# State mixer's front: gate tiles copied off PSUM by VectorE, silu from the copy, totals and head transposes between k-steps

### What does this kernel compute?

```python
proj = h @ w_in                                # h (1280, 1024)
z = proj[..., :D_INNER]                        # gates, 2048 channels = 16 tiles of 128
xbc = proj[..., D_INNER:D_INNER + D_XBC]       # 3072 channels = 24 tiles
dt_raw = proj[..., D_INNER + D_XBC:]           # 2 directions x 32 heads
xbc = jax.nn.silu(centred_dwconv(xbc, conv_w, conv_b, n_seg))
dt = jax.nn.softplus(dt_raw + dt_bias)
dA = dt * -exp(a_log)
cs = cumsum(dA) within chunks of 128 tokens    # "sums"; their last value is "tot"
... scan over 10 chunks, both directions ...
y = y * jax.nn.silu(z)
return rmsnorm(y, norm_w) @ w_out
```

### What was edited?

VectorE copies z0 to z5 from PSUM to three float32 buffers `zraw` (placed where the convolution's buffers lie later), and ScalarE takes silu from there; TensorE's next tile into the same accumulator waits for the copy (`zc`) and not for the silu (`sz`). The chunk totals are multiplied between k-steps of z4 and no longer ahead of it, the head transposes between k-steps of the first convolution tile and no longer of z5. ScalarE takes silu of z2 before the sums are copied. The other ten gate tiles are as before.

```diff
--- before.py
+++ after.py
@@ -42,7 +42,7 @@
     "m1", "rt", "h1T", "m2h", "m2", "x",
     "cdft", "Ya", "Yv", "mid", "mida", "midz", "cosft", "cosa", "ldft", "fTa", "fTv", "fo", "fta",
     "dt_mm", "dtv", "dta", "cum", "cuma", "cumv", "tabv", "taba", "hl_tr", "hlT",
-    "zz", "sz", "pj", "tma", "cva", "cvv", "cvs", "tr", "tm", "cbm", "cbt",
+    "zz", "zc", "sz", "pj", "tma", "cva", "cvv", "cvs", "tr", "tm", "cbm", "cbt",
     "seg", "lt", "mt", "ydone", "Y", "dg", "hz", "hbf", "ob", "yo", "xw", "kc", "hb", "ho",
     "yg", "sqg", "sqg_mm", "gln", "gst", "gbc", "gcp", "st_x",
     "yn", "wo", "to", "outf",
@@ -169,6 +169,7 @@
         shin = alloc("shin", 128, F32)
         R1 = off[0]
 
+        zraw = [place("zraw%d" % q, R1 + q * T * 4, T, F32) for q in range(3)]
         xTt = [alloc("xTt%d" % q, T, BF16) for q in range(3)]
         BgT = [alloc("BgT%d" % q, T, BF16) for q in range(2)]
         cvb = [rstd, alloc("cv1", T, F32)]
@@ -700,7 +701,9 @@
                 def z(zt, between=None):
                     if zt % 2 == 0:
                         zw[0], zw[1] = weights(8, 256)
-                    if 2 <= zt < 6 or zt >= 8:
+                    if 2 <= zt < 6:
+                        pe.wait_ge(S["zc"], at("zc", j, zt - 2))
+                    elif zt >= 8:
                         pe.wait_ge(S["sz"], at("sz", j, zt - 2))
                     elif zt >= 6:
                         pe.wait_ge(S["cvv"], at("cvv", j, 22 + zt - 6, "n"))
@@ -710,18 +713,23 @@
                         release(zw[0], "zz", j, zt)
 
 
+                def chunk_sums(part, lhsT):
+                    for d in range(2):
+                        outv = PM[d][:, 0:320].rearrange("p (c h) -> p c h", c=10)
+                        if part:
+                            pe.wait_ge(S["cuma"], at("cuma", j, d))
+                        else:
+                            pe.wait_ge(S["dtv"], at("dtv", j, "dAl"))
+                        mm(outv, lhsT[d], dAh[:, :, d * 32:(d + 1) * 32], True, False)
+                        mm(outv, lhsT[d], dAl[:, :, d * 32:(d + 1) * 32], False, True).then_inc(
+                            S["cum"], tick("cum", j, d, part))
+
                 z(2)
-                for d in range(2):
-                    outv = PM[d][:, 0:320].rearrange("p (c h) -> p c h", c=10)
-                    pe.wait_ge(S["dtv"], at("dtv", j, "dAl"))
-                    mm(outv, tri[d], dAh[:, :, d * 32:(d + 1) * 32], True, False)
-                    mm(outv, tri[d], dAl[:, :, d * 32:(d + 1) * 32], False, True).then_inc(S["cum"], tick("cum", j, d, 0))
                 z(3)
-                for d in range(2):
-                    outv = PM[d][:, 0:320].rearrange("p (c h) -> p c h", c=10)
-                    pe.wait_ge(S["cuma"], at("cuma", j, d))
-                    mm(outv, ones_b, dAh[:, :, d * 32:(d + 1) * 32], True, False)
-                    mm(outv, ones_b, dAl[:, :, d * 32:(d + 1) * 32], False, True).then_inc(S["cum"], tick("cum", j, d, 1))
+                chunk_sums(0, tri)
+                z(4, lambda ki: chunk_sums(1, (ones_b, ones_b)) if ki == 4 else None)
+                z(5)
+
                 def heads(u):
 
                     w, (c0, n4) = u // 3, QUADS[u % 3]
@@ -739,12 +747,9 @@
                     if ki >= 2:
                         heads(ki - 2)
 
-                z(4)
-                z(5, heads_between)
-
                 def project(t, wide, col0):
                     if t < 2:
-                        pe.wait_ge(S["sz"], at("sz", j, 4 + t))
+                        pe.wait_ge(S["zc"], at("zc", j, 4 + t))
                     else:
                         pe.wait_ge(S["cvv"], at("cvv", j, t - 2, "n"))
 
@@ -752,6 +757,8 @@
                         ada(0, 8 + t, t % 2)
 
                     def between(ki):
+                        if t == 0:
+                            heads_between(ki)
                         if t >= 3:
                             to_tm_between(t - 3, ki)
 
@@ -1096,11 +1103,15 @@
                 normed(q, mods[i % 2], 0, (5, 10), (7, 13) if i else (4, 12))
 
                 def sz(zt):
-                    act.wait_ge(S["zz"], at("zz", j, zt))
+                    if zt < 6:
+                        act.wait_ge(S["zc"], at("zc", j, zt))
+                    else:
+                        act.wait_ge(S["zz"], at("zz", j, zt))
                     if zt >= 14:
 
                         act.wait_ge(S["hl_tr"], at("hl_tr", j, 5))
-                    act.activation(out=ygT[:, zt, :], in_=PA[zt % 2][:, 0:T], func=AF.Silu).then_inc(S["sz"], tick("sz", j, zt))
+                    act.activation(out=ygT[:, zt, :], in_=zraw[zt % 3] if zt < 6 else PA[zt % 2][:, 0:T],
+                                   func=AF.Silu).then_inc(S["sz"], tick("sz", j, zt))
 
                 if j:
                     act.wait_ge(S["st_x"], at("st_x", j))
@@ -1115,6 +1126,7 @@
                 copy(dAh, dA).then_inc(S["dta"], tick("dta", j, "dAh"))
                 sz(0)
                 sz(1)
+                sz(2)
                 for d in range(2):
                     act.wait_ge(S["cum"], at("cum", j, d, 0))
                     outv = PM[d][:, 0:320].rearrange("p (c h) -> p c h", c=10)
@@ -1122,7 +1134,6 @@
                 act.wait_ge(S["cuma"], at("cuma", j, 1))
                 act.activation(out=e_offk, in_=cs, func=AF.Exp).then_inc(S["taba"], tick("taba", j, "eoff"))
 
-                sz(2)
                 act.wait_ge(S["cumv"], at("cumv", j, 1))
                 act.activation(out=kcd, in_=tot, func=AF.Exp).then_inc(S["taba"], tick("taba", j, "kcd"))
                 act.wait_ge(S["tabv"], at("tabv", j, "t1"))
@@ -1143,6 +1154,8 @@
                     g, r = t // 6, t % 6
                     ct = (g * 4 + r, 16 + g, 20 + g)[0 if r < 4 else r - 3]
                     act.wait_ge(S["pj"], at("pj", j, t))
+                    if t == 1:
+                        act.wait_ge(S["sz"], at("sz", j, 5))
                     if t >= 2:
                         act.wait_ge(S["cvs"], at("cvs", j, t - 2))
                     act.activation(out=cvb[t % 2], in_=PA[t % 2][:, 0:T], func=AF.Identity, bias=convb[:, ct:ct + 1],
@@ -1456,6 +1469,14 @@
                 kfb = rows[:, RW_KF:RW_KF + 20].rearrange("p (d c) -> p d c", d=2).unsqueeze(3).to_broadcast([128, 2, 10, 32])
                 ncut = rows[:, RW_CUT:RW_CUT + 19]
                 normed(q, i, 0, 48, mlp_tail(i - 1), (5, 10))
+                def keep_z(zt):
+                    dve.wait_ge(S["zz"], at("zz", j, zt))
+                    if zt >= 3:
+                        dve.wait_ge(S["sz"], at("sz", j, zt - 3))
+                    dve.tensor_copy(out=zraw[zt % 3], in_=PA[zt % 2][:, 0:T]).then_inc(S["zc"], tick("zc", j, zt))
+
+                keep_z(0)
+                keep_z(1)
                 if j:
                     dve.wait_ge(S["st_x"], at("st_x", j))
                 dve.wait_ge(S["dt_mm"], at("dt_mm", j))
@@ -1472,6 +1493,8 @@
                 dve.wait_ge(S["dtv"], at("dtv", j, "dA"))
                 tt(dAl, dA, dAh, ALU.subtract).then_inc(S["dtv"], tick("dtv", j, "dAl"))
                 dve.memset(shin, 1.0 / 32.0)
+                keep_z(2)
+                keep_z(3)
                 for d in range(2):
                     dve.wait_ge(S["cum"], at("cum", j, d, 1))
                     outv = PM[d][:, 0:320].rearrange("p (c h) -> p c h", c=10)
@@ -1485,6 +1508,7 @@
                 tt(kcd, kcd, kfb, ALU.mult).then_inc(S["tabv"], tick("tabv", j, "kcd"))
                 dve.wait_ge(S["taba"], at("taba", j, "t1"))
                 tt(wst, t1, dt_dch, ALU.mult).then_inc(S["tabv"], tick("tabv", j, "wst"))
+                keep_z(4)
                 dve.wait_ge(S["taba"], at("taba", j, "ldt"))
                 tt(negu, t1, cs, ALU.subtract).then_inc(S["tabv"], tick("tabv", j, "negu"))
                 dve.wait_ge(S["tabv"], at("tabv", j, "negu"))
@@ -1499,6 +1523,8 @@
                     dve.wait_ge(S["hl_tr"], at("hl_tr", j, u))
                     dve.tensor_copy(out=dst[:, c0 * 128:(c0 + n4) * 128],
                                     in_=PM[u % 2][:, 0:n4 * 128]).then_inc(S["hlT"], tick("hlT", j, u))
+                    if u == 1:
+                        keep_z(5)
 
                 def edge(ap):
 
```

### What does the profiler show before the change?

The page is one execution under the profiler, slowest core; times in us unless marked ns, Lnnn a source line. Parts: engine busy times, 40 slices in busy tenths (PEclk is TensorE's granted clock), DMA queues, the critical chain, the costliest instruction groups (busy, mean ns, idle before and its releaser), DMA issues.

```text
span 2554.5 us, 44731 instructions; the slowest of 8 cores (2543.7 to 2554.5 us)
## 1 busy us (share of the span) xinstructions
PE 2348.1 (92%) x16862; PEld 1298.5 (51%) x16862; DVE 1140.3 (45%) x1537; ACT 1035.4 (41%) x1421; POOL 380.4 (15%) x470
## 2 busy tenths in 40 slices
PE   2799899998999989999988998999999998989998
PEld 1355455554555544555544554555545554445554
DVE  0467178756331145431136736876543113353213
ACT  2566477734220045321046745775142103352201
POOL 1010355400111000011000015541001110000000
PEclk9999899999999989999999998999999999999999
DMA  9285232123666432566632323222357764023333
GB/s 194 43 135 95 56 94 77 64 59 55 117 118 118 82 91 34 95 118 126 136 79 43 58 46 88 80 68 67 58 99 116 117 99 115 9 50 59 66 58 99
DMA packets 71087, 215.87 MB, mean 85 GB/s; under 512 B 7776, under 2 KB 10208, under 8 KB 70880
## 3 DMA queue, kind: packets, MB, share of 16 engines
q0 software_dynamic: 42912, 151.28, 35.7%
q1 hardware_dynamic: 27968, 61.74, 7.2%
HBM read 332.78 MB, written 31.46 MB: 143 GB/s over the span
## 4 chain that ended last, share of the span: by engine, by line
PE 82%; ACT 6%; DVE 4%; issue 4%; DMA 3%; ACTq 0%; DVEq 0%; SPq 0%; POOL 0%; POOLq 0%
PE pa L475 77%; PE pm L475 5%; DMA arena<-xT 2%; DVE arena L1297 2%; DVE arena L1294 2%; ACT arena L1008 1%; ACT arena L1245 1%; DMA arena<-ssd_w_zx 1%; ACT arena L968 1%; ACT arena L1148 0%; ACT arena L987 0%; ACT arena L1230 0%; DVE pm L1297 0%; DVE arena L1425 0%; ACT arena L1103 0%
## 5 line engine op out<-in xcount | busy, mean ns | idle before, releaser
L475 PE MATMUL pa<-arena 128*128 128x512 bf16 (+5 forms) x14550 | 2246.7, 314 | 124.7 <-ACT arena L1095 27.7
L475 PEld LDWEIGHTS pa<-arena 128*128 128x128 bf16 (+2 forms) x14550 | 1189.0, 100 | 1097.5 <-issue 288.7
L1297 DVE TENSOR_TENSOR arena<-arena 128x1024 bf16<-128x1024 bf16 (+5 forms) x448 | 403.3, 912 | 443.5 <-ACT arena L1022 368.5
L1294 DVE SCALAR_TENSOR_TENSOR arena<-pa,arena 128x1279 f32<-128x1279 f32 (+3 forms) x164 | 203.5, 1255 | 470.5 <-PE pa L475 435.4
L1022 ACT ACTIVATE arena<-pa 128x1280 f32<-128x1280 f32 x128 | 158.1, 1238 | 391.9 <-PE pa L475 391.9
L975 ACT ACTIVATE arena<-arena 128x1280 bf16<-128x1280 f32 x56 | 71.1, 1270 | 562.4 <-DVE arena L1294 472.7
L475 PE MATMUL pm<-arena 128*128 128x2 bf16 (+4 forms) x2312 | 206.2, 211 | 72.5 <-ACT arena L968 22.5
L402 POOL TENSOR_TENSOR arena<-arena 128x512 bf16<-128x512 bf16 x160 | 207.1, 1297 | 312.4 <-PE pm L475 288.1
L1230 ACT ACTIVATE arena<-pa 128x512 bf16<-128x512 f32 x320 | 189.8, 600 | 124.6 <-PE pa L475 120.4
L1297 DVE TENSOR_TENSOR arena<-pa,arena 128x512 bf16<-128x512 f32 (+4 forms) x308 | 185.5, 613 | 109.4 <-PE pa L475 74.4
L968 ACT ACTIVATE arena<-pm 128x512 bf16<-128x512 f32 (+3 forms) x334 | 191.6, 593 | 82.8 <-PE pm L475 80.9
(11 more groups left out here) (43 smaller groups left out, 293.9 us busy)
## 6 DMA issues: line engine op xcount, KB each, us to landing
arena<-mlp_w POOLq DMA_DIRECT2D x128, 512.0 KB, 7.3
arena<-ada_w POOLq DMA_DIRECT2D x96, 512.0 KB, 5.8
st_out<-arena SPq DMA_DIRECT2D x80, 256.0 KB, 2.4
arena<-ssd_w_zx POOLq DMA_DIRECT2D x32, 512.0 KB, 5.8
arena<-xT SPq DMA_DIRECT2D x16, 640.0 KB, 12.3
arena<-ssd_w_out POOLq DMA_DIRECT2D x16, 512.0 KB, 9.2
arena<-dftA SPq DMA_DIRECT2D x16, 512.0 KB, 7.3
x_spill<-arena SPq DMA_DIRECT2D x8, 640.0 KB, 8.5
```

The lines of the kernel that those rows point to most:

```text
L475: return pe.matmul(out, lhsT, rhs, start=start, stop=stop, skip_group_check=True)
L1294: return dve.scalar_tensor_tensor(out=out, in0=in0, scalar=scalar, in1=in1, op0=op0, op1=op1)
L1297: return dve.tensor_tensor(out=out, in0=in0, in1=in1, op=op)
```

### How long did it take before?

| | |
|---|---|
| Median of 3 runs | 2552.99 us (2552.72 to 2612.07) |
| Profiled execution | 2556.01 us, of which span of the slowest core 2554.5 us |
| Spans of the 8 cores | 2543.7 to 2554.5 us |
| Granted TensorE clock, mean of each core | 0.974 to 0.977 |
| TensorE busy | 2348.1 us, 92% |
| VectorE busy | 1140.3 us, 45% |
| ScalarE busy | 1035.4 us, 41% |
| GpSimd busy | 380.4 us, 15% |
| Chain of waits, share of TensorE | 82% (ScalarE 6%, VectorE 4%, issue 4%, DMA 3%) |

### Faster or slower?

New time over old: 0.9867, so faster.

| | before | after |
|---|---|---|
| Median of 5 runs | 2552.99 us | 2518.70 us |
| Profiled execution | 2556.01 us | 2520.81 us |
| Span of the slowest core | 2554.5 us | 2519.3 us |
| Median span of the 8 cores | 2548.4 us | 2514.3 us |
| Granted clock, mean of each core | 0.974 to 0.977 | 0.980 to 0.982 |

The ratio of times is 0.9867 (95% interval 0.9855 to 0.9878), which is 34 us less (31 to 37). The ratio and all comparisons rest on undisturbed executions: two of before (2612.07 and 2609.67 us), one of after (2836.36 us, with the clock of four cores at 0.84) and eight in the experiments are left out there, and the experiments' medians are of the rest. The forecast was 2528 us, between 2514 and 2545.

A forecast was written before the change was run, and what follows sets the result against it. It took TensorE, held by ScalarE, to bound the state mixer's front: 16.7 us lost become 3.4, winning 13.3 us per layer, 26.6 for both, less 1 or 2 us for weights; forecast 2528 us, between 2514 and 2545.

The forecast's parts named there:

- TensorE's waits for ScalarE ahead of z2, z4 and z5: State mixer's front: TensorE stands 7.33, 0.52 and 4.86 us until ScalarE reads gate tiles; z2 then starts at once.
- The slow matmuls behind them: After the waits, z2 loses 2.34 us and the first nine matmuls of z5 lose 1.64 us.
- Two copies lie ahead of dt and make dAl 1.3 us later: VectorE's chain to dAl, 87.90 us before, ends some 1.3 us later, near 89.2 us.
- A copy costs 1.54 us: A VectorE copy of 1280 columns should cost what its pass over 1279 PSUM columns costs, 1.54 us.
- A new wait of 2.4 us ahead of the sums within chunks: TensorE ends z2 at 86.8 us and waits 2.4 us before the sums, with dAl near 89.2 us.
- About 1 us lost to z5's copy at the fifth transpose: VectorE's copy of z5, between the transposes' own copies, costs TensorE about 1 us at the fifth transpose.
- The convolution stage keeps the gain: Behind the front TensorE sets the pace in both layers; gain should stay, 1 or 2 us lost to weights in layer 0.
- Layer 2 as layer 0: Layer 2's front taken as equal to layer 0's: 16.7 us lost in each, 33.4 us for both.
- The way to a slower kernel: Copies lengthen the dt and tables chain, TensorE waits with clock down, nothing won: about 2565 us; over 2% slower 0.01.
- 16.7 us lost before: TensorE's waits and slow matmuls in one state mixer's front of the kernel before, 16.7 us together.
- 13.3: Gain for each layer's front in us: 3.4 us lost where 16.7 were; 26.6 us for both layers.

### Why was the prediction right in direction and range, and too small by a quarter?

The main cause: TensorE no longer waits for ScalarE in the front of the state mixer. Gate tiles z2 to z5 stood behind silu of earlier tiles, which ScalarE did only after dt and its tables; 12.7 us of such waits in each of two layers became 1.1 us, and the slow matmuls behind them went too. The kernel went from 2552.99 to 2518.70 us, 34 us. The front itself (on each core from the end of its dt matmuls to VectorE's first copy of a transposed convolution tile, the cores' median) went from 57.0 to 41.3 us in layer 0 and from 55.9 to 40.2 in layer 2. With the copies but the matmuls in their old order it took 2530.58 us; with the matmuls moved but no copies, 2555.76 us; the kernel before took 2552.76 us in the same runs. So the copies are the cause (22 us without the moves), and the moves gain nothing alone (3 us lost) and 12 us on top of the copies. ScalarE's new order (silu of z2 ahead of the sums' copy, three table loads in a front in place of five) was in all these kernels, so its share is not separated.

Point by point:

- *TensorE's waits for ScalarE ahead of z2, z4 and z5, 7.33, 0.52 and 4.86 us for each layer, go.* Right; 0.40 us for the first copy and 0.70 us at a transpose are what is left.
- *The slow matmuls behind them, 2.34 and 1.64 us, go too.* Right. The granted clock was 0.50 for 4.7 us and 0.51 for 3.3 us before, and 1.00 after. With TensorE held back 7.27 us ahead of z2 in the changed kernel, z2 and z3 took 11.22 us in place of 8.81, the first 4.8 us of them at a granted clock of 0.50. The Trainium skill, "TensorE: Matmul & The Clock Gate", section "What's actually happening", describes a gate that halves the clock of an idle TensorE and opens with activity; the trace agrees, 0.50 behind the idle and 0.99 later.
- *Two copies lie ahead of dt and make dAl 1.3 us later.* Right: from the end of the dt matmuls to dAl it was 5.65 us (82.25 to 87.90) and is 7.02 us (80.58 to 87.60), 1.37 more.
- *A copy costs 1.54 us, as a pass over 1279 PSUM columns.* Slightly less, 1.43 to 1.49 us. The Trainium skill, "VectorE: DVE Perf Modes", section "The TRN2 errata — SBUF-src ops pay a fixed extra latency per instruction", has 120 cycles plus one for each element at 0.96 GHz from PSUM to SBUF, by which an estimate is 1.46 us; the trace agrees with 1.43 to 1.49.
- *A new wait of 2.4 us ahead of the sums within chunks.* This is the step that failed. It took the sums to stay behind z2, where they were; the diff puts them behind z3. There dAl, at 87.60 us, is ready 2 us before they start, at 89.64, and the wait doesn't exist. With the sums put behind z2 the wait was 2.27 us, so it was sized well for the wrong kernel. Even there it would have been too cheap: that kernel's fronts are 4.1 and 4.0 us longer than the changed one's and not 2.3, since the clock fell behind 11 of its 16 waits (eight cores, two layers); it took 2525.67 us, 7 us more.
- *About 1 us lost to z5's copy at the fifth transpose.* 0.70 us.
- *The convolution stage keeps the gain, 1 to 2 us lost to weights in layer 0.* The gain stays, and the loss doesn't show: from the third tile on it runs 889 and 891 matmuls in 110 us, before and after, and on each core it was 122.8 us from the first to the last of VectorE's copies of transposed tiles in layer 0 before and 122.5 after (medians).
- *Layer 2 as layer 0.* Right: the front became 15.7 us shorter in both.
- *The way to a slower kernel, a longer chain through dt and tables.* The chain did get longer (1.37 us to dAl), but z3, z4 and the first convolution tile now lie over it. With the copies and without the moves it did cost: 2.28 us behind z2 and 2.52 us at the first transpose in layer 0, 2.28 and 2.87 us in layer 2.

The sum: 16.7 us lost before, less 1.1 us of waits, is 15.6 us for each layer, 31.2 for both; the fronts measured 15.7 us shorter each. The forecast had 13.3, since it charged the 2.4 us wait, and took 1 to 2 us off for weights. The other 3 us up to the measured 34 are not in these terms. 1.1 us of them lie ahead of the first front (the cores end layer 0's dt matmuls at 80.6 us by the median before and at 79.5 after) and some 2 us behind the second, in code that was not changed. Between single executions such stretches differ by as much (the one behind layer 2's convolution took 1049.9 to 1055.0 us in six profiled kernels), so that the change caused these 3 us is not shown.

### What carries over to other kernels?

When a PSUM accumulator waits for an engine that has a long chain of other work first, let an engine that is free copy it out and do the function from the copy: here 12 copies of 1.43 to 1.49 us bought 22 us. Then move the small matmuls that depend on the chain until their input is ready, so that TensorE doesn't stop again; price such a stop at more than its own length, because the clock may fall behind it. And before pricing a wait, write down the new order of the instructions line by line, since one line of a diff (here the place of the sums) made or unmade a wait of 2.3 us in each layer.

### What did the runs show of the hardware?

Two kernels make TensorE stop for 2.27 us behind z2 in both layers: the changed one with the sums within chunks put back there, and the one with the copies but the matmuls in their old order. Of the 32 such stops (two kernels, eight cores, two layers) 17 were followed by slow matmuls, 11 in the first kernel and six in the second, and 15 by none. Where the clock of a slow stretch was read, it was 0.54 and 0.58 over the next 3.6 and 3.5 us. The same core, doing the same work, lost 1.7 us behind the stop in layer 0 (38 matmuls in 8.88 us) and nothing in layer 2 (7.19 us). So the length of a stop alone does not tell what it costs; what else decides is not shown.

The second kernel's later stops behave alike: one of the eight of 2.52 us in layer 0 and three of the eight of 2.87 us in layer 2 were followed by slow matmuls. Behind stops of 7.3 to 7.7 us the clock fell in all 32 cases (the kernel before, and the changed one with the stop ahead of z2 put back), but by a varying amount: in the kernel before, where all 24 are on record, the next 24 matmuls took 5.81 to 7.30 us against 4.49 at full speed.
